# One pipeline for the gated linear part: GpSimd's products go to VectorE, the last level's to ScalarE

## The chip, the core and the metric

The kernel runs on one core of a Trainium2 chip. The metric is the device time of one execution in microseconds (us): before the change 2861.34, the median of three runs (2859.98 to 2864.64). A core has five engines that work in their own order and wait for each other by semaphores: PE (TensorE, matrix products into PSUM), VectorE (DVE), ScalarE (ACT), GpSimd (POOL) and SyncE (SP), which here only issues DMA transfers.

## What is computed

One layer of a streaming encoder: RMS norm of x, an input projection into eight parts, two mixers side by side, an output projection, a residual and a last norm. Sequence 2048, width 1024, everything in 32-bit floats. The change lies in the first mixer, a gated linear recurrence over 8 heads of 128 x 128, cut here to its core:

```
# hgrn2: S_t = diag(f_t) S_{t-1} + k_t i_t^T,  o_t = S_t^T q_t,  k = 1 - f (with a lower bound)
decay  = exp(b_t - b_s) for s <= t           # b: cumulative sum of log f inside a chunk
scores = einsum('bhtd,bhsd,bhtsd->bhts', q, k, decay)
o      = einsum('bhts,bhsv->bhtv', scores, i) + einsum('bhtd,bhdv->bhtv', q * exp(b), state)
state  = exp(b_last) * state + einsum('bhsd,bhsv->bhdv', k * exp(b_last - b), i)
o_a    = rms_norm(o) * silu(gate)
```

## The kernel before

The program runs in stages with a barrier between them: `condition`, `project`, `hgrn` (the gated linear part, the one that changes), `stick` (attention) and `output`. Inputs of `hgrn` lie in device memory as written by `project`: q (`gq`), f and k (`gf`) with the head's 128 channels on partitions and 2048 tokens on columns; values (`gi`) and gates (`gg`) with tokens on partitions. Its result goes to `o_scr`.

`hgrn` works on two heads at a time (e = 0, 1), a turn u; there are four turns, written as a loop of two (Fori i) with two turns inside. The decay between two tokens of a chunk of 128 is built by levels. At level s PE multiplies k and q for all blocks of tokens (L1016, halves of 64 tokens apart), and VectorE takes from the product those entries that are valid at that level into the tile `near`, with `copy_predicated` under a mask (L1147, 512 columns at a time, levels 0 to 5). Then q of each pair's later block is multiplied by the decay total of the earlier block (VectorE, L1153 at level 0 with f itself, L1160 at levels 1 to 7), and k of each earlier block by the total of the later one (GpSimd, L1101). The totals of pairs are themselves products, level by level (GpSimd, L1088). At level 6 ScalarE takes the entries (L1053, L1054), at level 7 it takes the quarter between the two halves of a chunk (L1061) and puts `near` into the score tile `sc` (L1073, L1074).

The tail follows, for both heads: PE transposes k (L1031) and ScalarE copies it to `kt` (L1064); PE multiplies `kt` by the values (L1034), and VectorE runs the recurrence of the state over the 16 chunks, one step of 128 columns after the other (L1170); PE makes the outputs from scores and values (L1036) and from q and state (L1038); ScalarE squares them (L1067), VectorE sums the squares (L1180) and multiplies the outputs by the gate (L1183) into `og`, which SyncE stores (L960). Then the next turn begins.

PSUM is eight banks, four per head (`ps[e][b]`), taken in turn by levels and tail (`HOME`, `TURN`). q has four buffers, the other inputs one per head of the pair. Each engine follows its own written order; waits are on counters (`mm_ready`, `bank_free`, `q_level`, `k_level`, `tot_ready`, `og_ready`). SyncE loads the next turn's q and f once level 0 and 1 of this turn are done, k once it is transposed, values and gates once the tail is done.

Of the kernel before, what the change touches and what calls it, by code (L numbers as in the profile page):

```python
# [22 lines left out]
ALU = mybir.AluOpType  # L23
# [3 lines left out]
P = 128  # L27
# [815 lines left out]
def hgrn(nc, io, keep, ahead, scr, o_scr):  # L843

    with ExitStack() as stack:  # L850
        m = Mem(nc, stack)
        HB = P // 2
        q = m.sb("hq", [P, 4, SEQ])
        f = m.sb("hf", [P, 2, SEQ])
        k = m.sb("hk", [P, 2, SEQ])
        val = m.sb("hi", [P, 2, TB, GD])
        gat = m.sb("hg", [P, 2, TB, GD])
# [4 lines left out]
        og = m.sb("hog", [P, 2, TB, GD])  # L862
        sqr = m.sb("hsqr", [P, 2, 512])
        near = m.sb("hnear", [P, 2, TB, HB])
        mask = m.sb("hmask", [P, NPRED, HB], I32)
        ps = [[m.ps(f"hps{e}{b}", [P, 512]) for b in range(4)] for e in range(2)]

        mask_in = m.sem("mask_in")
        q_in = [m.sem(f"q_in{s}") for s in range(4)]
        k_in = [m.sem(f"k_in{e}") for e in range(2)]  # L870
        f_in = [m.sem(f"f_in{e}") for e in range(2)]
        val_in = [m.sem(f"val_in{e}") for e in range(2)]
        gat_in = [m.sem(f"gat_in{e}") for e in range(2)]
        zeroed = m.sem("h_zeroed")
        placed = [m.sem(f"h_placed{e}") for e in range(2)]
        mm_ready = [m.sem(f"mm_ready{e}") for e in range(2)]
        bank_free = [[m.sem(f"bank_free{e}{b}") for b in range(4)] for e in range(2)]
        q_level = m.sem("q_level")
        k_level = m.sem("k_level")
        tot_ready = m.sem("tot_ready")  # L880
        sq_ready = m.sem("hsq_ready")
        red_ready = m.sem("hred_ready")
        st_step = m.sem("st_step")
        passed = m.sem("h_passed")
        og_ready = m.sem("og_ready")
        og_stored = [m.sem(f"og_stored{e}") for e in range(2)]
        n_two = GH // 4
        STEPS = 11
        KL = 2 * (NLEV - 1)
        T_, DS_, O_ = 8, 9, 10  # L890

        BANKS = [2 if s < NLEV - 1 else 4 for s in range(STEPS)]
        HOME = [2 * (s % 2) if s < NLEV - 1 else 0 for s in range(STEPS)]
        MM0 = [sum(BANKS[:s]) for s in range(STEPS + 1)]
        MB = MM0[STEPS]
        TURN = [[sum(HOME[x] <= b < HOME[x] + BANKS[x] for x in range(s)) for b in range(4)] for s in range(STEPS + 1)]

        def count(i, u, each, c):

            return i * (2 * each) + (u * each + c)  # L900
# [13 lines left out]
        def level_views(t, e, j, side):  # L914

            return t[:, e, :].rearrange("p (b s m) -> p b s m", s=2, m=1 << j)[:, :, side, :]

        def pair_tot(e, j, side):
            nb = SEQ >> (j + 1)
            one = tot_at(e, j).rearrange("p (b s) -> p b s", s=2)[:, :, side]  # L920
            return one.unsqueeze(2).to_broadcast([P, nb, 1 << j])

        with nc.Block() as block:
            @block.sync
            def _(sp):
                sp.sem_inc(og_stored[0], 16)
                sp.sem_inc(og_stored[1], 16)
                def load_qkf(i, u, first):
                    for e in range(2):
                        rows = bass.ds(i * (4 * P) + (2 * u + e) * P, P)  # L930
                        if u >= 2:

                            sp.wait_ge(mm_ready[e], count(i, u - 2, MB, MB))
                        if first:
                            sp.dma_start(k[:, e, :], scr["gf"][1][rows, :]).then_inc(k_in[e], 16)
                        sp.dma_start(q[:, 2 * (u % 2) + e, :], scr["gq"][0][rows, :]).then_inc(q_in[2 * (u % 2) + e], 16)
                        if e == 0 and not first:

                            sp.wait_ge(q_level, count(i, u - 1, 2 * NLEV, 4))
                            sp.wait_ge(k_level, count(i, u - 1, KL, 2))  # L940
# [942 lines left out]
```

## Time and profile before

| what | us |
|---|---|
| median of three runs | 2861.34 (2859.98 to 2864.64) |
| profiled execution, its own time | 2863.2 |
| its span in the trace | 2861.4 |
| the stage `hgrn`, from its first DMA issue to the next stage's first VectorE instruction | 1430.44 to 1784.06 |

The profile is one execution. Times are us from the start of the span unless marked ns. A row of the trace names the line of the kernel, the engine and the operation, output and inputs (partitions x columns), a count, and then the busy time and the mean duration of one in ns; behind the second bar is the time for which the engine idled just before, and what ended it ("<-"). A timeline row has start and length in us. "xN" behind a matrix product of 32-bit floats counts records, two for each product (one for a transpose). PEclk is the granted clock of TensorE as a share of full speed.

### The profile page before, as it was taken

What the parts mean: (1) busy time and instruction counts of PE and PEld (TensorE: products, weight loads), DVE (VectorE), ACT (ScalarE), POOL (GpSimd) and SP (SyncE); (2) the same over time, 40 slices, a digit from 0 to 9 for tenths busy, and PEclk for the clock granted to TensorE, in tenths of its full rate; (3) what the DMA queues carried; (4) which work ended last, traced back from release to release, by engine and by line L of the source; (5) the groups of instructions that cost most, each with busy time, mean ns of one, the idle gap of its engine ahead of it and who ended that gap; (6) DMA issues with size and microseconds to landing.
All of it is one profiled execution on the core that took longest, in us unless ns stands there. A gap on an engine that the chain in (4) does not pass through costs nothing. (4 is left out here: it accounts for less than half of the span.)

```text
span 2861.4 us, 56621 instructions
## 1 busy us (share of the span) xinstructions
PE 2638.2 (92%) x23456; PEld 2266.2 (79%) x23456; DVE 1870.4 (65%) x1898; ACT 1216.7 (43%) x1577; POOL 594.9 (21%) x389
## 2 busy tenths in 40 slices
PE   7899999999799999999957776999999999699998
PEld 6687888888587788888757676898988999578887
DVE  4755553555756554455378887999999999644443
ACT  5333333434233333333311222788888888411110
POOL 1522222222532222222175553000000000000000
PEclk9899999999899999999989999899999999899999
DMA  7335553333334553333255542233223210522221
GB/s 317 132 111 162 169 162 89 98 109 96 133 125 136 173 167 111 105 96 111 74 210 178 178 158 67 104 105 105 83 84 105 105 46 17 208 94 88 88 88 44
DMA packets 235380, 345.73 MB, mean 121 GB/s; under 512 B 10240, under 2 KB 174464, under 8 KB 216192
## 3 DMA queue, kind: packets, MB, share of 16 engines
q1 hardware_dynamic: 234688, 341.70, 36.7%
q8 instruction: 184, 3.01, 0.4%
q14 instruction: 60, 0.49, 0.1%
q10 hardware_dynamic: 448, 0.53, 0.1%
HBM read 220.55 MB, written 121.63 MB: 120 GB/s over the span
## 5 line engine op out<-in xcount | busy, mean ns | idle before, releaser
L592 PE MATMUL b_ps<-hc_hi,w 128*128 128x512 f32 x3584 | 931.9, 396 | 36.7 <-DVE u L735 16.9
L592 PEld LDWEIGHTS b_ps<-hc_hi,w 128*128 128x128 f32 x3584 | 668.2, 190 | 177.1 <-issue 23.7
L592 PE MATMUL b_ps<-hc_lo,w 128*128 128x512 f32 x1792 | 486.3, 394 | 0.0
L735 DVE TENSOR_TENSOR u<-b_ps,u 128x512 f32<-128x512 f32 x320 | 220.0, 688 | 347.9 <-PE b_ps L592 347.3
L592 PEld LDWEIGHTS b_ps<-hc_lo,w 128*128 128x128 f32 x1792 | 340.5, 190 | 73.7
L1485 DVE TENSOR_TENSOR_SCAN run<-akeep,later_row 128x1024 f32<-128x1024 f32 x144 | 320.5, 2266 | 3.1 <-ACT akeep L1454 3.1
L1454 ACT ACTIVATE akeep<-z_ps 128x1024 f32<-128x1024 f32 x272 | 279.5, 1029 | 74.8 <-PE z_ps L1367 74.4
L1485 DVE TENSOR_TENSOR_SCAN run<-akeep,run,later_row 128x1024 f32<-128x1024 f32 x128 | 293.0, 2330 | 9.7 <-ACT akeep L1454 9.5
L1444 ACT ACTIVATE wt<-t_ps 128x1024 f32<-128x1024 f32 x272 | 279.4, 1027 | 25.6 <-PE t_ps L1381 24.1
L391 POOL TENSOR_TENSOR w_sum<-w_raw 128x512 f32<-128x512 f32 x64 | 87.1, 1360 | 921.0 <-PE b_ps L592 521.8
L1397 PE MATMUL o_ps<-wt,ad 128*64 128x128 f32 x4352 | 268.2, 276 | 0.0
L1367 PE MATMUL z_ps<-ak,aq 64*128 64x512 f32 (+3 forms) x1920 | 242.7, 382 | 13.5 <-ACTq L1426 11.8
L1397 PEld LDWEIGHTS o_ps<-wt,ad 128*64 128x64 f32 x4352 | 235.6, 137 | 9.1
L1016 PE MATMUL hps<-hq,hk 128*64 128x64 f32 x3584 | 128.0, 235 | 90.9 <-DVE hq L1160 35.4
L1381 PEld LDWEIGHTS t_ps<-ident,run 64*128 64x128 f32 x4352 | 175.3, 140 | 41.9 <-issue 36.6
L1381 PE MATMUL t_ps<-ident,run 64*128 64x64 f32 x4352 | 195.7, 227 | 8.9 <-issue 8.9
L1367 PEld LDWEIGHTS z_ps<-ak,aq 64*128 64x128 f32 x1920 | 182.0, 191 | 24.6 <-issue 12.0
L1016 PEld LDWEIGHTS hps<-hq,hk 128*64 128x64 f32 x3584 | 120.8, 149 | 98.2 <-issue 87.0
L653 ACT ACTIVATE stt<-pt_ps 128x512 f32<-128x512 f32 x128 | 76.4, 599 | 224.3 <-PE pt_ps L609 220.1
L429 DVE TENSOR_TENSOR w<-w_sum,w 128x2048 fp32r<-128x2048 f32 x64 | 146.2, 2284 | 12.4 <-ACT w L418 12.2
L418 ACT ACTIVATE w<-w_sum 128x2048 fp32r<-128x2048 f32 x63 | 120.4, 1911 | 46.8 <-POOL w_sum L396 46.3
L1660 ACT ACTIVATE wo_raw<-wo_raw 128x1024 f32<-128x1024 f32 x16 | 17.0, 1060 | 283.8 <-DVE wo_raw L1735 283.8
(164 smaller groups left out, 3299.3 us busy)
## 6 DMA issues: line engine op xcount, KB each, us to landing
w_raw<-in_w_in SPq DMA_DIRECT2D x64, 1024.0 KB, 6.1
o<-s_o SPq DMA_DIRECT2D x16, 1024.0 KB, 5.9
h_raw<-in_w_ada SPq DMA_DIRECT2D x8, 1024.0 KB, 7.9
xg<-in_x SPq DMA_DIRECT2D x4, 2048.0 KB, 15.5
s_gq<-u SPq DMA_DIRECT2D x32, 256.0 KB, 4.8
s_gf<-u SPq DMA_DIRECT2D x32, 256.0 KB, 3.8
s_gk<-sg SPq DMA_DIRECT2D x32, 256.0 KB, 4.2
s_qhi<-sg SPq DMA_DIRECT2D x32, 256.0 KB, 4.6
```

What stands on the lines that cost most here:

```text
L391: nc.gpsimd.tensor_tensor(t[:, 3], raw[:, 1], raw[:, 0], ALU.subtract).then_inc(done, 1)
L418: nc.scalar.activation(pt["w_hi"][:, n % 2, a:b], w_source(pt, n, piece), ACT.Copy).then_inc(pt["w_high"], 1)
L429: nc.vector.tensor_tensor(pt["w_lo"][:, n % 2, a:b], w_source(pt, n, piece), pt["w_hi"][:, n % 2, a:b].bitcast(F32), ALU.subtract).then_in ...
L592: mm = nc.tensor.matmul(bank[:, :], wt[:, n % 2, j, k * P:(k + 1) * P], ht[:, j, k * 512:(k + 1) * 512], start=(j < 4 and c == 0), stop=(c ...
L735: nc.vector.tensor_tensor(dst, bank[:, :], add, ALU.add).then_inc(sum_ready, 1)
L1016: mm = nc.tensor.matmul(ps[e][b][h * HB:(h + 1) * HB, r * HB:(r + 1) * HB], k[:, e, half], q[:, 2 * u + e, half], start=True, stop=True)
L1367: mm = nc.tensor.matmul(z_ps[e][:, cols], q[rows, b, qp, toks], k[rows, b, kp, keys], start=(j == 0), stop=(j == 2))
L1381: mm = nc.tensor.transpose(t_ps[:, h * 512 + j * HQ:h * 512 + (j + 1) * HQ], src[rows, j * P:(j + 1) * P], keep["ident"][rows, rows])
L1397: mm = nc.tensor.matmul(o_ps[e * SD:(e + 1) * SD, cols], delta[:, b, k0 + j, e * SD:(e + 1) * SD], wt[:, (2 * n + e) % 4, :, (m0 + j) * HQ ...
L1444: nc.scalar.activation(wt[:, (2 * n1 + e) % 4, :, :], t_ps[:, :].rearrange("p (h n) -> p h n", h=2), ACT.Identity, scale=-1.0, bias=1.0).t ...
L1454: nc.scalar.activation(keepf[:, e, n % 2, :], z_ps[e][:, :], ACT.Sigmoid, scale=-SCALE).then_inc(keep_ready, 1)
L1485: nc.vector.tensor_tensor_scan(run[:, e, n % 2, :][:, ::-1], keepf[:, e, n % 2, :][:, ::-1], later[:, lo:lo + D][:, ::-1], start, ALU.mult ...
```

## The change

GpSimd has no work left in `hgrn`. VectorE multiplies both q and k at levels 1 to 6 and makes the totals; the last product (level 7, blocks of 64 tokens) is made by ScalarE, 16 activations of 64 columns with the total as scale per partition, once for k and once for q of each head (`whole_half`). Masked copies take both halves at once (1024 columns) at level 0 and only the later blocks (`later_blocks`) at levels 1 to 5. The squares are summed by ScalarE itself (`accum_out`), in four activations a bank, so VectorE's reductions go. The gated outputs are written over the values (`val`), and stored in halves; gates are loaded in four chunks per head through one buffer per head.

The order is one list of slots. In turn u the slots are levels 1 to 6 of pair u, then level 0 of pair u+1, then level 7 of pair u; in each slot, the tail of pair u-1 is run beside them in pieces: transposes T0 to T3, state products D0 to D3, outputs O0 to O3, by the list `AT`. After the last pair comes a turn with a tail alone. PSUM: two banks per head for levels (`lv`), two for the tail (`tl`); T, D and O pieces take the two in turn. q has six buffers, k four, `near` four. The loops (Fori) are gone: the program is written out.

```diff
+        q = m.sb("hq", [P, 6, SEQ])
+        k = m.sb("hk", [P, 4, SEQ])
+        gat = m.sb("hg", [P, 2, 4, GD])
+        sqr = m.sb("hsqr", [P, 4, GD])
+        near = m.sb("hnear", [P, 4, TB, HB])
+        lv = [m.ps(f"hlv{e}", [P, D]) for e in range(2)]
+        tl = [m.ps(f"htl{e}", [P, D]) for e in range(2)]
...
+        def slots(u):
+            if u == NU:
+                return [None] * 8
+            return [(u, s) for s in range(1, NLEV - 1)] + [(u + 1, 0) if u + 1 < NU else None, (u, NLEV - 1)]
...
+        PIECES = ["T0", "T1", "T2", "T3", "D0", "D1", "O0", "D2", "O1", "D3", "O2", "O3"]
+        AT = [("T0", "T1"), ("T2", "T3"), ("D0",), ("D1",), ("O0", "D2"), ("O1", "D3"), ("O2",), ("O3",)]
+        def bank_of(name):
+            return PIECES.index(name) % 2
...
             @block.sync
+                def load_f(u, e):
+                    if u >= 1:
+                        sp.wait_ge(mul_done[e], muls_through(u - 1, 1))
+                        sp.wait_ge(tot_ready[e], 7 * (u - 1) + 1)
+                    sp.dma_start(f[:, e, :], scr["gf"][0][rows_of(u, e), :]).then_inc(f_in[e], 16)
+                def load_k(u, e):
+                    if u:
+                        sp.wait_ge(lv_ready[e], INDEX[u - 1, 0] + 1)
+                    if u >= 2:
+                        sp.wait_ge(tl_ready[e], pieces_through(u - 2, "T3"))
+                    sp.dma_start(k_of(u, e), scr["gf"][1][rows_of(u, e), :]).then_inc(k_in[e], 16)
+                def load_gat(u, e, b):
+                    if u or b:
+                        sp.wait_ge(og_ready[e], 4 * u + b)
+                    sp.dma_start(gat[:, e], chunks(scr["gg"][0], 4 * b, 4, u, e)).then_inc(gat_in[e], 16)
+                def load_val(u, e, a):
+                    if u >= 1:
+                        sp.wait_ge(og_stored[e], 16 * (2 * (u - 1) + a + 1))
+                    sp.dma_start(val[:, e, 8 * a:8 * a + 8], chunks(scr["gi"][0], 8 * a, 8, u, e)).then_inc(val_in[a][e], 16)
...
             @block.tensor
+                def turned(u, e, b):
+                    if b < 2:
+                        pe.wait_ge(ends_done[e], 2 * u + 1)
+                        if u:
+                            pe.wait_ge(og_ready[e], 4 * (u - 1) + b + 3)
+                    else:
+                        pe.wait_ge(kt_ready[e], 4 * u + b - 1)
...
+                def outputs(u, e, b):
+                    if b == 0:
+                        pe.wait_ge(placed[e], u + 1)
+                        pe.wait_ge(ends_done[e], 2 * u + 2)
+                    pe.wait_ge(st_step[e], 15 * u + min(4 * b + 4, 15))
+                    if 1 <= b <= 2:
+                        pe.wait_ge(og_ready[e], 4 * u + b)
...
+                for u in range(NU + 1):
+                    for n, here in enumerate(slots(u)):
+                        for e in range(2):
+                            if u and n >= 2:
+                                tail(u - 1, e, AT[n])
+                            if here:
+                                level(*here, e)
+                            if u and n < 2:
+                                tail(u - 1, e, AT[n])
...
             @block.scalar
+                def place(u, e):
+                    act.wait_ge(lv_ready[e], INDEX[u, 7] + 1)
...
+                    nc.scalar.activation(whole[0:HB, :, HB:P], src[0:HB, :, :], ACT.Copy).then_inc(lv_free[e], 1)
+                    whole_half(u, e, True)
+                    act.wait_ge(lv_free[e], INDEX[u, 6] + 1)
+                    nc.scalar.activation(whole[0:HB, :, 0:HB], near_of(u, e)[0:HB], ACT.Copy)
+                    nc.scalar.activation(whole[HB:P, :, HB:P], near_of(u, e)[HB:P], ACT.Copy).then_inc(placed[e], 1)
+                def whole_half(u, e, of_k):
+                    act.wait_ge(tot_ready[e], 7 * u + 6)
+                    j = NLEV - 2
+                    t, one = (k_of(u, e), 0) if of_k else (q_of(u, e), 1)
+                    for c in range(TB):
+                        part = t[:, c * P + one * HB:c * P + (one + 1) * HB]
+                        by = tot_at(e, j)[:, 2 * c + 1 - one:2 * c + 2 - one]
+                        ins = nc.scalar.activation(part, part, ACT.Copy, scale=by)
+                    ins.then_inc(ends_done[e], 1)
...
+                    for r in range(4):
+                        n = (2 * u + e) * TB + 4 * b + r
+                        sq = nc.scalar.activation(sqr[:, r, :], quad(e, bank_of(f"O{b}"))[:, r * P:(r + 1) * P], ACT.Square,
+                                                  accum_out=keep["stats"][:, n:n + 1])
...
+                            for name in (AT[n] if u else ()):
+                                if name[0] == "T":
+                                    turned(u - 1, e, int(name[1]))
+                                elif name[0] == "O":
+                                    squares(u - 1, e, int(name[1]))
+                            if u and n == 1:
+                                whole_half(u - 1, e, False)
+                            if here and here[1] == NLEV - 2:
+                                side(u, e)
+                            elif here and here[1] == NLEV - 1:
+                                place(u, e)
-            @block.gpsimd
...
             @block.vector
+                        qq, kk = one_side(q_of(u, e), j, 1), one_side(k_of(u, e), j, 0)
+                        nc.vector.tensor_tensor(qq, qq, pair_tot(e, j, 0), ALU.mult).then_inc(mul_done[e], 1)
+                        nc.vector.tensor_tensor(kk, kk, pair_tot(e, j, 1), ALU.mult).then_inc(mul_done[e], 1)
+                    if s < NPRED:
...
+                            dst, which, src = (later_blocks(v, s - 1) for v in (dst, which, src))
+                        nc.vector.copy_predicated(dst, which, src).then_inc(lv_free[e], 1)
+                    if s < NLEV - 1:
+                        total(u, e, s + 1)
...
+                def gated(u, e, b):
+                    dve.wait_ge(gat_in[e], 16 * (4 * u + b + 1))
+                    dve.wait_ge(sq_ready, 8 * u + 2 * b + e + 1)
+                    nc.vector.tensor_tensor(val[:, e, 4 * b:4 * b + 4, :], quad(e, bank_of(f"O{b}")).rearrange("p (c n) -> p c n", c=4),
+                                            gat[:, e], ALU.mult).then_inc(og_ready[e], 1)
...
+                for u in range(NU + 1):
+                    for n, here in enumerate(slots(u)):
                         for e in range(2):
+                            if here:
+                                level(*here, e)
+                            if u:
+                                tail(u - 1, e, AT[n])
```

## Rows read from the trace of the kernel before

**Rows 1.** The page, busy time of each engine over the span.
```profile
PE 2638.2 (92%) x23456; PEld 2266.2 (79%) x23456; DVE 1870.4 (65%) x1898; ACT 1216.7 (43%) x1577; POOL 594.9 (21%) x389
```

**Rows 2.** Busy time by window: PE, PEld, DVE, ACT, POOL, clock, DMA share, GB/s.
```profile
1431.00:1780.00 349.00, 242.20 (x4704) 232.57 (x4704) 286.57 (x348) 74.84 (x144) 189.09 (x112) 0.93 0.46 156
```

**Rows 3.** Timeline of VectorE: the stage's first copy, last turn's first, last product.
```profile
1440.92 0.74 DVE L1147 COPY_PREDICATED hnear<-hmask,hps 128x512 f32<-128x512 int32 x1 [3.82 <-PE hps L1016]
...
1698.20 1.33 DVE L1147 COPY_PREDICATED hnear<-hmask,hps 128x512 f32<-128x512 int32 x2 [0.42 <-DVE hog L1183]
...
1777.96 0.68 DVE L1183 TENSOR_TENSOR hog<-hps,hg 128x512 f32<-128x512 f32 x1
```

**Rows 4.** Timeline of GpSimd and VectorE, two places in the stage.
```profile
1452.45 3.81 POOL L1101 TENSOR_TENSOR hk<-hk,hf 128x1024 f32<-128x1024 f32 x1 [9.49 <-PE hps L1016]
1454.75 2.60 DVE L1160 TENSOR_TENSOR hq<-hq,hf 128x1024 f32<-128x1024 f32 x1
...
1665.25 2.16 POOL L1101 TENSOR_TENSOR hk<-hk,htot 128x1024 f32<-128x1024 f32 x1 [0.69 <-PE hps L1028]
1665.57 2.93 DVE L1160 TENSOR_TENSOR hq<-hq,htot 128x1024 f32<-128x1024 f32 x1
```

**Rows 5.** Groups by line, VectorE, whole span.
```profile
L1160 DVE TENSOR_TENSOR hq<-hq,htot 128x1024 f32<-128x1024 f32 x48 | 100.6, 2116 | 5.2 <-PE hps L1016 2.6 <-PE hps L1028 2.6
L1147 DVE COPY_PREDICATED hnear<-hmask,hps 128x512 f32<-128x512 int32 x96 | 66.5, 736 | 19.0 <-PE hps L1016 14.6 <-issue 3.6 <-DVE hog L1183 0.8
L1711 DVE TENSOR_TENSOR o<-o,stats 128x1024 f32<-128x1024 f32 x32 | 37.5, 1215 | 2.2 <-DMA o<-s_o 2.2
L1153 DVE TENSOR_TENSOR hq<-hq,hf 128x2048 f32<-128x2048 f32 x8 | 18.2, 2273 | 0.0
```

**Rows 6.** Timeline of VectorE: one of the groups of four state steps.
```profile
1508.66 1.50 DVE L1170 SCALAR_TENSOR_TENSOR hst<-hst,htot,hps 128x128 f32<-128x128 f32 x4 [0.29 <-PE hps L1034]
```

**Rows 7.** Timeline of PE: one level, one head's transposes, state products of two heads.
```profile
1642.41 2.08 PE L1016 MATMUL hps<-hq,hk 128*64 128x64 f32 x64 [0.96 <-DVE hq L1160]
...
1665.87 1.96 PE L1031 MATMUL hps<-ident,hk 128*128 128x128 f32 x16 [0.79 <-DVE hq L1160]
...
1505.78 6.86 PE L1034 MATMUL hps<-hi,hkt 128*128 128x128 f32 x60
```

**Rows 8.** ScalarE: groups by line, then three rows of its timeline.
```profile
L222 ACT ACTIVATE h_raw<-xt_ps,shift,mul 128x512 f32<-128x512 f32 x16 | 10.8, 814 | 9.1 <-DVE mul L296 9.1
L1064 ACT ACTIVATE hkt<-hps 128x512 f32<-128x512 f32 x32 | 16.1, 628 | 0.1
L1073 ACT ACTIVATE hsc<-hnear 64x1024 f32<-64x1024 f32 x8 | 8.5, 1058 | 0.6
L213 ACT ACTIVATION_READ_ACCUMULATOR junk<-xg 128x1 f32 x16 | 3.1, 193 | 0.0
...
1489.90 0.37 ACT L1053 ACTIVATE hnear<-hps 32x256 f32<-32x256 f32 x1 [62.35 <-PE hps L1016]
1490.29 0.38 ACT L1054 ACTIVATE hnear<-hps 32x256 f32<-32x256 f32 x1
...
1503.09 4.03 ACT L1064 ACTIVATE hkt<-hps 128x512 f32<-128x512 f32 x8
```

**Rows 9.** DMA issues: count, KB each, median us from issue to landing.
```profile
s_gi<-stt SPq DMA_DIRECT2D x32, 256.0 KB, 4.5
...
hg<-s_gg SPq DMA_DIRECT2D x8, 1024.0 KB, 9.0
```

**Rows 10.** Timeline of PE behind its longer waits in the stage.
```profile
1438.69 3.68 PE L1016 MATMUL hps<-hq,hk 128*64 128x64 f32 x64 [13.50 <-DMA hq<-s_gq]
1447.05 5.31 PE L1016 MATMUL hps<-hq,hk 128*64 128x64 f32 x128 [4.68 <-issue]
...
1537.12 6.26 PE L1016 MATMUL hps<-hq,hk 128*64 128x64 f32 x128 [6.00 <-DVE hq L1153]
```

**Rows 11.** Busy time by window, columns as in rows 2.
```profile
1438.00:1443.00 5.00, 3.68 (x64) 3.50 (x64) 1.23 (x2) 0.00 (x0) 1.89 (x1) 0.50 1.00 421
```

More of the change, by code:

```diff
@@ L890, in hgrn @@
[L890 to L900, printed above, removed]
+        zeroed = m.sem("h_zeroed")
@@ new lines, in tail @@
+                def tail(u, e, names):
+                    for name in names:
+                        {"T": turned, "D": step, "O": outputs}[name[0]](u, e, int(name[1]))
+                for e in range(2):
+                    level(0, 0, e)
+                for u in range(NU + 1):
+                    for n, here in enumerate(slots(u)):
+                        for e in range(2):
+                            if u and n >= 2:
[4 more added lines that the diff above has]
+                                tail(u - 1, e, AT[n])
@@ new lines, in steps @@
+                def steps(u, e, b):
+                    dve.wait_ge(tl_ready[e], pieces_through(u, f"D{b}"))
+                    if b == 0:
+                        dve.wait_ge(tot_ready[e], 7 * (u + 1))
+                    decay = decay_at(u, e)
+                    for r in range(4):
+                        c = 4 * b + r
+                        if c == TB - 1:
+                            break
+                        if c:
+                            dve.wait_ge(st_step[e], 15 * u + c)
+                        nc.vector.scalar_tensor_tensor(state[:, e, c + 1, :], state[:, e, c, :], decay[:, c:c + 1],
+                                                       quad(e, bank_of(f"D{b}"))[:, r * P:(r + 1) * P], ALU.mult, ALU.add).then_inc(st_step[e], 1)
@@ new lines, in gated, with tail @@
+                def gated(u, e, b):
[3 more added lines that the diff above has]
+                                            gat[:, e], ALU.mult).then_inc(og_ready[e], 1)
+                def tail(u, e, names):
+                    for name in names:
+                        if name[0] == "D":
+                            steps(u, e, int(name[1]))
+                    for name in names:
+                        if name[0] == "O":
+                            gated(u, e, int(name[1]))
@@ L1189, in stick @@
+                for e in range(2):
+                    level(0, 0, e)
+                for u in range(NU + 1):
+                    for n, here in enumerate(slots(u)):
+                        for e in range(2):
+                            if here:
+                                level(*here, e)
+                            if u:
+                                tail(u - 1, e, AT[n])
 def stick(nc, io, keep, ahead, scr, o_scr):
```

434 lines of the change are left out of this document (188 added, 246 removed).

## Prediction

> **What bounds the kernel now.** Start with the busy line of the page [rows 1]: PE is busy for 92% of the span, but that is an average, and the change touches one stage. So next read the busy time of each engine inside that stage, 1431 to 1780 us [rows 2]. There PE has 242 of 349 us, ScalarE 75, VectorE 287: VectorE is the fullest. Its timeline [rows 3] gives the frame: first masked copy at 1440.92, the last of four turns (two heads each) from 1698.20 to 1778.64, 80.4 us; the four stand one behind the other.
>
> Are VectorE's 287 us work? Put a product of q beside the GpSimd product of k that runs at that time [rows 4]. GpSimd's at 1452.45 ends at 1456.26; VectorE's, begun at 1454.75, ends at 1457.35, 1.09 us later. GpSimd's at 1665.25 ends at 1667.41; VectorE's, begun at 1665.57, ends at 1668.50, again 1.09 later, though it is booked with 2.93. A product with two SBUF inputs stands until GpSimd's is over and then needs about 1.1 us. The mean of 2.12 over 48 of them, and of 1.22 for a 128x1024 product in a stage where GpSimd is idle, say the same [rows 5]. Some 0.9 us of each of 56 (8 more stand in level 1), about 50 of the 287 us, is waiting for GpSimd.
>
> **The change, part by part.** From here VectorE is counted from start to start, 0.08 us under the duration, as its rows overlap.
>
> *All of GpSimd's multiplications go to VectorE, the last level's to ScalarE.* Per head VectorE now has:
> - 12 products 128x1024 (q and k, levels 1 to 6) at 1.13: 13.6 us.
> - The first product, 128x2048: 2.19.
> - Masked copies: before 12 of 512 columns at about 0.64; now one of 1024 in level 0 (1.2), and in levels 1 to 5 the later blocks alone, 512 columns: 5 x 0.64. Together 4.4 us. Should a strided PSUM read not halve the copy, it is 5 x 0.5 more per head, 20 in all; the stride-2 product at 1454.75 [rows 4] needed no more than a dense one, so I take the half.
> - The totals of pairs, 1024 to 16 columns: 1.13, and 1.7 for the six small ones by 0.15 us and 1.04 ns a column (the line through 1.22 at 1024 and 2.27 at 2048): 2.8 us.
> - 15 state steps: four last 1.50, with 0.3 ahead of them [rows 6]: 6.6 us.
> - 4 gated products at 0.60 (0.68 long [rows 3]): 2.4 us. The reductions behind the squares are gone.
>
> That is 32.0 us a head, 256 us in all. 96 products at 1.09 or 1.22 would move it by -4 or +9.
>
> *PE* per turn: 16 level steps of 2.08, transposes 3.9, and at 0.114 us a record (60 in 6.86) 60 records of state and 124 of output products [rows 7]: 58 us, under VectorE's 64. In a slot it fits too: output bank, state bank and level are 1.8 + 0.9 + 2.1 = 4.8 us for one head, while VectorE has 4.5 to 5.5 for the other. At the sixth level, the shortest, I count 0.8 us of idling per turn.
>
> *The edge of a turn.* k can be transposed only after its last scaling, now on ScalarE: 16 activations of 64 columns with a pointer as scale, for each half (of q, of k) of each head. The trace has none such. Copies of 512 columns start 0.504 apart (eight in 4.03); those with two pointers keep ScalarE busy for 10.8 us in 16, 0.675 each: 0.085 a pointer. Between 512 and 1024 columns the slope is (1058 - 628)/512 = 0.84 ns a column. So from below 0.504 + 0.085 - 448 x 0.84/1000 = 0.21. From above the nearest short activation: 0.39 from start to start [rows 8]. I take 0.24, close to the line of the longer rows: 3.9 us a half (3.4 to 6.2).
>
> The page "ScalarE: Activation LUTs" of the Trainium skill, section "What ACT_TABLE_LOAD costs", gives an activation 186 ns and 0.833 ns a column, 93 ns more for a pointer, and an overlap of 93 with its neighbour: 0.24 us here. But its "Rules for kernel authors" send products to VectorE and budget 0.3 us plus the columns for each activation; by that a half would cost 5.6, and it speaks against this edit. No row here shows which holds at 64 columns.
>
> Count from A, where VectorE ends level 0 of the next pair's first head. PE is through with the second head's level 0 some 1.4 us before A, then makes the first head's fourth output bank and its last level: 2.4 after A. ScalarE: copy (1.06), k half: 7.6; two more copies: 9.8; four squares of 128 columns, each with a readout of 0.19 [rows 8], 1.7 together: 11.5; then the second head's copy and k half: 16.5. PE works in order and stands at that head's transposes until then, ends them at 17.8, and behind them comes level 2: 19.9. VectorE meanwhile has the second head's level 0 (5.2), two gated products (1.2) and level 1 twice (7.0), so is done at 13.4. It idles 6.7 us, and 0.7 more a little later, when ScalarE scales q ahead of the second head's transposed copies: 7.4. The last gate chunk hides in it: loaded from 5.2 on, when the buffer comes free, and with 4.5 us for 256 KB [rows 9] there at 9.7. The first edge, with no tail ahead of it, I count 6 us, the two others 7.4.
> PE stands for 5 us there. Behind a wait of 6.00 us 128 records took 6.26 us instead of 4.2, and behind 13.5 us 64 took 3.68 instead of 2.08 [rows 7, 10], at a granted clock of 0.50 [rows 11], the lower level. I add 1.5 per edge.
>
> *Start.* q and k of the first head come as before, at 1438.69; level 0 takes 3.68 [rows 10], VectorE begins at 1442.6. The second head's come at 1447.05 as before: VectorE idles 2.9.
>
> *The last tail stands alone.* Counted in the same way from the end of the last sixth level: the second head's last level at 9.5, its k half 20, its transposed copies (behind the first head's q half) 30, state steps 31 to 36, then four rounds of output bank, squares and gated product, each of which needs a bank that the one before frees and a gate chunk of its own: 38, 43, 48, 52 for the first head and 55.1 for the second. VectorE works 20.4 of it, idles 34.7. PE is sparse there; about 10 us of it lie on this chain, and would double at the lower clock: 5 more.
>
> *Sum.* 1442.6 + 256 + 2.9 (start) + 20.8 + 4.5 (edges, clock) + 2.4 (sixth levels) + 39.7 (tail) = 1768.9 against 1778.64, 9.8 less. The last store is half as long: 1 us. So 11 less than the profiled run's 2863.2 (span 2861.4): 2852; the median shown is 1.9 lower: **2850**.
>
> *DMA.* SyncE's queue waits for f at level 1 and for k at the tail's last transposes; behind them stand the tail's gate chunks, first needed two slots later. The value halves wait for the stores that free them, one slot past level 6, and are needed some 20 us later. I cost all this at nothing; without that cover a landing of 9 us (a 1 MB gate's [rows 9]) would come in per turn.
>
> **Rivals.**
> 1. *ScalarE's scalings decide (slower).* At 0.39 us a half takes 6.2, 2.35 more. Two halves lie on each edge's path, 5 us x 3; four on the last tail, 9: 24 us more, 2874. For it: PE stands in order behind them. Against: the start-to-start rows. It decides from 0.31 us on: 24 us for 0.15 is 1.6 per 0.01, and 11 are to be eaten.
> 2. *Gate chunks come late.* At 9.0 us, as the 1 MB loads, instead of 4.5: three rounds of the last tail are 4 to 5 us later, 2863. Against: a quarter of the size.
> 3. *The edges hide.* Scalings at 0.21, PE's clock kept (4.5 + 5), and an edge 3.7 shorter: 2850 - 9.5 - 11 = 2830.
> 4. *A product costs VectorE 2.1 us by itself.* 96 of them 0.95 longer: 2940. The equal 1.09 behind both GpSimd ends [rows 4] all but excludes it.
>
> **How the numbers follow.** Forecast 0.59, rival 1 0.15, rival 2 0.08, rival 3 0.17, rival 4 0.01. A measurement here tells about 0.2%, 5.7 us, from no change. The forecast's own range is 2838 to 2864 (product bounds, clock loss none to double): of its 0.59, 0.48 are faster and 0.11 the same. Rival 3 is faster (0.17); rivals 1 and 2 hold 0.09 of the same, and with rival 4 0.15 slower. Faster 0.65, same 0.20, slower 0.15. The range, 2830 to 2874, reaches to rivals 1 to 3 at their values.
>
> **What would show it.** Right: no GpSimd work after 1431; products of q and k at 1.2 us; VectorE busy for about 260 us in the stage; three gaps of 6 to 9 us in VectorE, each ended by PE's level 2 behind transposes that waited for ScalarE; 55 to 60 us from the last sixth level to the last gated product. Wrong: products above 1.4, masked copies of 512 columns above 1.0, scalings above 0.31 us from start to start, VectorE waiting for gates in mid-turn, or PE the fuller engine.

## The result and the profile after

The changed kernel takes **2833.38 us** (median of four runs, 2830.23 to 2835.32) against 2862.99 of the kernel before on the same chip: ratio **0.9897**, 95% interval 0.9882 to 0.9911, so 29.6 us less. The forecast was 2850: right direction, inside the range, but 11 us of gain where 30 came.

The page, busy time of each engine over the span, after:

```profile
PE 2646.7 (93%) x23456; PEld 2269.7 (80%) x23456; DVE 1841.6 (65%) x1915; ACT 1289.8 (46%) x2017; POOL 405.8 (14%) x277
```

PE has the same records as in [rows 1]; GpSimd (POOL) lost 189 us of work, ScalarE gained 73. The windows (columns as in [rows 2]): first the stage, then VectorE's time from its first product to its last, cut where each next turn begins, then two short stretches for the clock.

```profile
1431.00:1762.00 331.00, 258.27 (x4733) 243.23 (x4735) 258.83 (x369) 149.95 (x586) 0.00 (x0) 0.91 0.51 173
...
1440.52:1491.64 51.12, 34.64 (x928) 33.06 (x930) 47.35 (x52) 2.35 (x4) 0.00 (x0) 0.86 0.61 218
1491.64:1558.19 66.55, 55.64 (x1104) 52.27 (x1100) 59.97 (x87) 33.64 (x122) 0.00 (x0) 0.95 0.33 117
1558.19:1628.10 69.91, 61.07 (x1176) 57.42 (x1176) 62.24 (x92) 36.96 (x146) 0.00 (x0) 0.98 0.53 183
1628.10:1697.50 69.40, 58.99 (x1112) 55.47 (x1112) 62.21 (x92) 36.95 (x146) 0.00 (x0) 0.98 0.32 93
1697.50:1750.52 53.02, 38.37 (x328) 36.77 (x328) 18.06 (x43) 38.11 (x166) 0.00 (x0) 0.87 0.70 226
...
1564.00:1580.00 16.00, 12.02 (x226) 11.27 (x226) 10.49 (x11) 14.62 (x53) 0.00 (x0) 1.00 0.70 203
1720.00:1730.00 10.00, 8.20 (x55) 8.00 (x55) 3.81 (x12) 9.87 (x37) 0.00 (x0) 0.79 0.99 387
```

GpSimd has nothing left in the stage. A turn of 80.4 us became one of 70, with VectorE at work for 62 of it. Over the whole stage PE is now as full as VectorE (258.27 and 258.83 us). VectorE's costs by line, and ScalarE's scalings:

```profile
L1222 DVE TENSOR_TENSOR hk<-hk,htot 128x1024 f32<-128x1024 f32 x40 | 48.6, 1215 | 0.0
L1221 DVE TENSOR_TENSOR hq<-hq,htot 128x1024 f32<-128x1024 f32 x40 | 48.6, 1214 | 4.2 <-PE hlv L1062 4.0
L1248 DVE SCALAR_TENSOR_TENSOR hst<-hst,htot,htl 128x128 f32<-128x128 f32 x120 | 41.4, 347 | 18.0 <-PE htl L1089 14.9
L1233 DVE COPY_PREDICATED hnear<-hmask,hlv 128x512 f32<-128x512 int32 x40 | 37.4, 935 | 0.0
...
L1205 DVE TENSOR_TENSOR htot<-htot 128x512 f32<-128x512 f32 (+5 forms) x48 | 16.1, 336 | 0.0
...
L1158 ACT ACTIVATE hk<-hk,htot 128x64 f32<-128x64 f32 x128 | 31.4, 337 | 0.0
```

Products take 1.21 us, as forecast, and no longer the 2.12 of [rows 5]. VectorE's timeline: the first product, copies of level 1 and of level 3, the waits at the second and the third edge, and the last tail with its state steps. (The edges are the places where one turn passes into the next; there are three.)

```profile
1440.52 2.29 DVE L1214 TENSOR_TENSOR hq<-hq,hf 128x2048 f32<-128x2048 f32 x1 [5.14 <-PE hlv L1062]
...
1455.72 1.27 DVE L1233 COPY_PREDICATED hnear<-hmask,hlv 128x512 f32<-128x512 int32 x1
...
1471.11 0.67 DVE L1233 COPY_PREDICATED hnear<-hmask,hlv 128x512 f32<-128x512 int32 x1
...
1574.73 0.69 DVE L1254 TENSOR_TENSOR hi<-htl,hg 128x512 f32<-128x512 f32 x1 [5.51 <-ACT hsqr L1172]
...
1644.62 0.69 DVE L1254 TENSOR_TENSOR hi<-htl,hg 128x512 f32<-128x512 f32 x1 [5.51 <-ACT hsqr L1172]
...
1711.79 0.69 DVE L1254 TENSOR_TENSOR hi<-htl,hg 128x512 f32<-128x512 f32 x1 [7.90 <-ACT hsqr L1172]
1724.41 1.50 DVE L1248 SCALAR_TENSOR_TENSOR hst<-hst,htot,htl 128x128 f32<-128x128 f32 x4 [11.93 <-PE htl L1089]
1727.37 5.74 DVE L1248 SCALAR_TENSOR_TENSOR hst<-hst,htot,htl 128x128 f32<-128x128 f32 x16 [1.46 <-PE htl L1089]
...
1746.48 0.69 DVE L1254 TENSOR_TENSOR hi<-htl,hg 128x512 f32<-128x512 f32 x1 [3.71 <-DMA hg<-s_gg]
...
1749.83 0.69 DVE L1254 TENSOR_TENSOR hi<-htl,hg 128x512 f32<-128x512 f32 x1 [0.49 <-DMA hg<-s_gg]
```

The last gated product ends at 1750.52; before it was 1778.64 [rows 3]. That is 28.1 of the 29.6 us of span, and 1.8 of it lies ahead of the stage (its first memset begins at 1428.94 instead of 1430.78). Behind the stage 1.5 us more are saved. So the stage itself, from its first memset to the end of its last gated product, went from 347.9 to 321.6 us: 26.3 us less.

VectorE's waits in the stage (what waited, total, times, longest):

```profile
DVE hi L1254 <- ACT hsqr L1172: 20.2, 4, 7.9
...
DVE hi L1254 <- DMA hg<-s_gg: 10.0, 5, 3.7
...
DVE hq L1221 <- PE hlv L1062: 8.0, 7, 2.9
```

What ends the 5.51 us at the edge is seen in ScalarE's timeline of that moment:

```profile
1566.48 1.02 ACT L1144 ACTIVATE hsc<-hlv 64x1024 f32<-64x1024 f32 x1 [0.86 <-PE hlv L1059]
1567.40 3.92 ACT L1158 ACTIVATE hk<-hk,htot 128x64 f32<-128x64 f32 x16
1571.22 1.04 ACT L1147 ACTIVATE hsc<-hnear 64x1024 f32<-64x1024 f32 x1
1572.28 1.05 ACT L1148 ACTIVATE hsc<-hnear 64x1024 f32<-64x1024 f32 x1
1573.36 0.28 ACT L1172 ACTIVATE hsqr<-htl 128x128 f32<-128x128 f32 x1
...
1574.51 1.01 ACT L1144 ACTIVATE hsc<-hlv 64x1024 f32<-64x1024 f32 x1
1575.41 3.93 ACT L1158 ACTIVATE hk<-hk,htot 128x64 f32<-128x64 f32 x16
```

The second head's squares stand behind the first head's copies and k half. PE's timeline shows what the second k half releases, and that its standing is cut in two; the last row is the same level at the third edge.

```profile
1575.57 2.08 PE L1062 MATMUL hlv<-hq,hk 128*64 128x64 f32 x64 [2.25 <-ACT hsc L1144]
1579.39 1.09 PE L1076 MATMUL htl<-ident,hk 128*128 128x128 f32 x8 [1.74 <-ACT hk L1158]
1580.42 2.08 PE L1062 MATMUL hlv<-hq,hk 128*64 128x64 f32 x64
...
1645.47 3.57 PE L1062 MATMUL hlv<-hq,hk 128*64 128x64 f32 x64 [2.24 <-ACT hsc L1144]
```

### The profile page after: what moved, and what is told of

It reads as the page before. It is cut to its first block and busy times, and to the rows that moved or that the text cites. A ratio compares the mean times of both kernels' runs of the same rounds, so it can differ in the third digit from the quotient of the medians.

```text
span 2831.8 us, 56392 instructions
## 1 busy us (share of the span) xinstructions
PE 2646.7 (93%) x23456; PEld 2269.7 (80%) x23456; DVE 1841.6 (65%) x1915; ACT 1289.8 (46%) x2017; POOL 405.8 (14%) x277
## 5 line engine op out<-in xcount | busy, mean ns | idle before, releaser
L1537 ACT ACTIVATE wt<-t_ps 128x1024 f32<-128x1024 f32 x272 | 279.3, 1027 | 24.2 <-PE t_ps L1474 22.7
L1062 PE MATMUL hlv<-hq,hk 128*64 128x64 f32 x3584 | 126.6, 234 | 40.1 <-DMA hq<-s_gq 18.1
L1062 PEld LDWEIGHTS hlv<-hq,hk 128*64 128x64 f32 x3584 | 119.1, 148 | 47.6 <-issue 19.7
```

The costliest lines, as they stand in the source:

```text
L1062: mm = nc.tensor.matmul(out[h * HB:(h + 1) * HB], kk[:, half], qq[:, half], start=True, stop=True)
L1537: nc.scalar.activation(wt[:, (2 * n1 + e) % 4, :, :], t_ps[:, :].rearrange("p (h n) -> p h n", h=2), ACT.Identity, scale=-1.0, bias=1.0).t ...
```

## The experiments

Each was timed in five rounds beside the kernel before (2861.6 to 2863.7 us, by chip); a ratio is to that kernel. Diffs are against the changed kernel; where a run needed another counter, k's and q's loads share theirs.

What lies ahead of the stage is the same code in every run, yet the stage begins anywhere between 1423.67 us (e3) and 1431.88 us (e1) of the profiled executions, and what follows its last gated product takes 1079.5 to 1085.7 us. So two whole times can differ by several us that no edit made. The table sets the stage itself beside them: from its first memset to the end of the last gated product, in the one profiled execution of each kernel. How much a stage differs from execution to execution is not known.

| kernel | us | against the changed kernel | stage begins | stage, us | against the changed kernel |
|---|---|---|---|---|---|
| before | 2862.99 | +29.6 | 1430.78 | 347.9 | +26.3 |
| changed | 2833.38 | | 1428.94 | 321.6 | |
| e1 | 2849.46 | +16.1 | 1431.88 | 333.5 | +11.9 |
| e2 | 2893.42 | +60.0 | 1426.09 | 382.0 | +60.4 |
| e3 | 2818.81 | -14.6 | 1423.67 | 310.8 | -10.8 |
| e4 | 2825.12 | -8.3 | 1423.81 | 316.4 | -5.2 |
| e5 | 2869.26 | +35.9 | 1428.96 | 358.7 | +37.1 |
| e6 | 2830.55 | -2.8 | 1425.84 | 320.1 | -1.5 |
| e7 | 2856.06 | +22.7 | 1427.03 | 340.9 | +19.3 |
| e8 | 2842.45 | +9.1 | 1428.44 | 331.1 | +9.5 |
| e9 | 2841.12 | +7.7 | 1428.47 | 330.0 | +8.4 |
| e10 | 2843.40 | +10.0 | 1430.94 | 330.1 | +8.5 |
| c1 | 2817.21 | -16.2 | 1424.26 | 308.1 | -13.5 |
| c2 | 2828.33 | -5.1 | 1428.20 | 315.0 | -6.6 |
| c3 | 2814.09 | -19.3 | 1426.06 | 306.3 | -15.3 |
| c4 | 2816.11 | -17.3 | 1427.33 | 303.7 | -17.9 |

**Which half of the change gains?** *e1*: the k products of levels 1 to 6 go back to GpSimd, the pipeline stays.

```diff
+            @block.gpsimd
...
+                            nc.gpsimd.tensor_tensor(kk, kk, pair_tot(e, j, 1), ALU.mult).then_inc(k_done[e], 1)
...
-                        nc.vector.tensor_tensor(kk, kk, pair_tot(e, j, 1), ALU.mult).then_inc(mul_done[e], 1)
```

> The changed kernel, but the products of k at levels 1 to 6 (48 of 128x1024) are GpSimd's again; the pipeline, the totals on VectorE and ScalarE's last scalings stay. Theory A (a VectorE product with two SBUF inputs stands while GpSimd works, so taking the work off GpSimd is what the change lives on): the q products grow from 1.2 to about 2 us or more, VectorE's busy time does not fall by the 54 us that leave it, and the time is 2840 to 2870 against 2833 of the changed kernel. Theory B (the overlap of tail and levels is what the change lives on, and an engine more only helps): VectorE loses 54 us of work, PE with 58 us a turn becomes the bound, and the time is 2800 to 2825.

Measured 2849.46, ratio 0.9951 (0.9936 to 0.9966): theory A, though the q products grew to 1.6 us and not to 2; the totals behind them took the rest. By line:

```profile
L1237 DVE TENSOR_TENSOR hq<-hq,htot 128x1024 f32<-128x1024 f32 x40 | 63.8, 1596 | 1.6 <-PE hlv L1065 1.5
L1221 DVE TENSOR_TENSOR htot<-htot 128x512 f32<-128x512 f32 (+5 forms) x48 | 54.4, 1134 | 0.0
...
L1205 POOL TENSOR_TENSOR hk<-hk,htot 128x1024 f32<-128x1024 f32 x40 | 96.6, 2418 | 80.1 <-PE hlv L1065 80.1
```

VectorE gave away 48 products and got nothing for it: its totals of pairs now take 1134 ns instead of 336, its q products 1596 instead of 1214, and in the window 1431:1762 it is busy for 265.8 us instead of 258.8 (the stage of e1 ends 3 us behind that window). Its rows stretch while GpSimd multiplies.

*e2*: every product stays where the change put it, but the tail runs alone behind its pair's levels.

```diff
-                for u in range(NU + 1):
-                    for n, here in enumerate(slots(u)):
...
+                for u in range(NU):
+                    for here in slots(u):
+                        for e in range(2):
+                            if here:
+                                level(*here, e)
+                    for n in range(8):
+                        for e in range(2):
+                            tail(u, e, AT[n])
```

> The changed kernel without the overlap: each pair's tail runs alone, after the levels of its pair (level 0 of the next pair still ahead of it); all products stay on VectorE and ScalarE. Theory B (the overlap carries the gain): a tail alone takes 53 us from the sixth level, 35 of them idle on VectorE, of which the next pair's level 0 covers 9; against 5.5 to 6.5 us of idling at an edge that is some 20 us more for each of three turns, 2890 to 2905, slower than the kernel before. Theory A (GpSimd out of the way carries it): VectorE's work per turn is 62 us and the old tail idled only about 8 us a turn, so about 2840, near the changed kernel.

2893.42, ratio 1.0113 (1.0095 to 1.0131): theory B, slower than before. One of its waits:

```profile
DVE hst L1249 <- PE htl L1089: 86.8, 26, 19.1
```

In the changed kernel that wait is 14.9 us. Without the overlap the change is 60 us longer and a loss; with it, but with k's products left on GpSimd (e1), it gains 14 us against before; with both, 30. No run moves the products alone, in the order and with the tail of the kernel before: what they are worth there is not shown.

**What is ScalarE's chain worth?** *e5* makes each scaling in two activations of 32 columns, which lengthens a half from 3.92 to 6.9 us.

```diff
-                        ins = nc.scalar.activation(part, part, ACT.Copy, scale=by)
+                        for x in (part[:, 0:HB // 2], part[:, HB // 2:HB]):
+                            ins = nc.scalar.activation(x, x, ACT.Copy, scale=by)
```

> Each of ScalarE's scalings of 64 columns is made as two of 32: a half takes about 32 x 0.21 = 6.8 us instead of 3.9. It prices rival 1 of the prediction. Theory A (two halves lie on each edge's path, three to four on the last tail): 2.9 to 5 us per edge, 9 to 11 in the tail, 2852 to 2860. Theory B (the edges have slack for them): at most 5 us more, 2838.

2869.26, ratio 1.0024 (1.0015 to 1.0032), is above A's range: its mechanism at a higher price, 36 us for 3.0 us a half, 12 per us where rival 1 had 10 (24 for 2.35). *e3* goes the other way: k's last scaling becomes one VectorE product per head (*e4*: q's as well).

```diff
...
-                    whole_half(u, e, True)
...
                     if s == NLEV - 1:
...
+                        nc.vector.tensor_tensor(kk, kk, pair_tot(e, j, 1), ALU.mult).then_inc(mul_done[e], 1)
                         return
```

> One part undone: the last scaling of k is one VectorE product of 128x1024 per head again (8 x 1.13 = 9 us more work on VectorE), ScalarE keeps that of q. Theory A (ScalarE's chain sets the edges and the last tail): the second head's squares and transposes come 4 to 8 us earlier; VectorE's wait of 5.5 us at an edge shrinks to about 2, less 2.3 of new work, and the last tail loses 7: 2820 to 2826. Theory B (VectorE's work decides, the waits at the edges are made by gate loads or PE and only move): 2842.

> The other half undone too: the last scalings of k and q are both VectorE products (16 x 1.13 = 18 us more than the changed kernel), ScalarE has none. Theory A (k's half sets the edges, q's is nearly hidden and costs only in the last tail): against the run with k alone on VectorE (2819) 9 us more work, of which some 4 come back in the last tail: 2822 to 2826. Theory B (ScalarE's chain decides with either half, all of it should go): 2810 to 2817.

e3 2818.81, ratio 0.9847 (0.9832 to 0.9863); e4 2825.12, 0.9877 (0.9862 to 0.9893): theory A for both, e3 a little below its range. VectorE's waits for the squares, e5 and then e3 (20.2 us in the changed kernel):

```profile
DVE hi L1255 <- ACT hsqr L1173: 35.1, 6, 11.3
```

```profile
DVE hi L1260 <- ACT hsqr L1171: 5.7, 2, 4.4
```

k's scaling stands on the path from the last level to the next pair's level 2: VectorE has 9.8 us more work (8 x 1.22), and the kernel is 14.6 us shorter, the stage 10.8; the rest lies ahead of the stage, where nothing was changed. Moving q's as well makes it 6.3 us longer again (the stage 5.6): its 9.8 us of VectorE's time cost more than they free.

*e9* makes both heads' last squares ahead of the first head's copies and k half.

```diff
+                            if u and n == 7:
+                                if e == 0:
+                                    for x in range(2):
+                                        squares(u - 1, x, 3)
...
```

> The changed kernel, with ScalarE making the squares of both heads' last output bank ahead of the first head's place and scalings. Theory A (the wait of 5.5 us at each edge is ended by the squares, but the path is ScalarE's chain of copies and halves to PE's transposes and level 2): VectorE no longer waits for the squares, waits for PE's level a little later instead, 2829 to 2835 us. Theory B (the squares' place in ScalarE's order alone costs the edge): three edges some 5 us shorter, 2817 to 2820.

2841.12, ratio 0.9926 (0.9913 to 0.994). Both numbers missed; A's mechanism, with a loss of 8 us (in the stage as well). Waits:

```profile
DVE hst L1253 <- PE htl L1089: 24.5, 8, 17.9
DVE hq L1226 <- PE hlv L1062: 17.0, 11, 4.5
...
DVE hi L1259 <- ACT hsqr L1172: 10.2, 4, 4.1
```

The wait for the squares halves (20.2 to 10.2), those for PE's state products and levels grow by 9.6 and 9.0: counted from A, the first k half starts at 7.6 us instead of 4.6. The squares end the edge's wait; the k halves are the path.

**Why are the state steps shorter?** The kernel before had, behind each group of four, a wait of VectorE for its own last step and a signal to PE. *e10* puts the two back, with a counter that nobody waits for.

```diff
+                        if r == 3 or c == TB - 2:
+                            dve.wait_ge(st_step[e], 15 * u + c + 1)
+                            nc.vector.sem_inc(st_free[e], 1)
```

> The changed kernel, with the signal of the kernel before put back: after each group of four state steps VectorE waits for its own last step and raises a counter (that nobody waits for). Theory A (the gaps of 0.3 us between groups come from this wait and signal, and leaving it out was a gain of the change that the forecast's 6.6 us a head kept in): 32 gaps of 0.3 us come back, 24 of them in full turns, 7 to 10 us more, 2840 to 2843 us, with rows of VectorE waiting for its own state step. Theory B (the gaps came from PE's state bank being late, which the overlap has ended): no more than 2 us, 2833 to 2835.

2843.4 (2835.76 to 2848.44), ratio 0.9928 (0.9913 to 0.9942): 10 us more, the stage 8.5, theory A. Its timeline:

```profile
1524.55 1.52 DVE L1248 SCALAR_TENSOR_TENSOR hst<-hst,htot,htl 128x128 f32<-128x128 f32 x4
1526.31 1.23 DVE L1221 TENSOR_TENSOR hq<-hq,htot 128x1024 f32<-128x1024 f32 x1 [0.24 <-DVE hst L1248]
```

0.24 of idling and the lost overlap of 0.08 make 0.32 a group, times 32 groups 10 us. The wait alone is not it: ahead of every further step of a group VectorE also waits for its own last step, and four steps of 0.347 take 1.50, so 0.04 each. e10 does not part the wait from the signal behind it. The waits of the kernel before had said so for 24 of its groups:

```profile
DVE hst L1170 <- DVE hst L1170: 6.3, 24, 0.3
```

**Why are two of the five masked copies not halved?** Those of levels 1 and 2, with blocks of one and two tokens, take 1.27, the others 0.67. *e6* packs the masks dense (and has two gate buffers per head, for the gate waits of the last tail; to make room, the squares go into `kt`); *e7* lets PE multiply only the later blocks' columns, so that the copy's source in PSUM is dense; *e8* lays out `near` so that its target runs over 16 floats or more.

```diff
 e6:
-                    sp.dma_start(gat[:, e], chunks(scr["gg"][0], 4 * b, 4, u, e)).then_inc(gat_in[e], 16)
+                    sp.dma_start(gat[:, e, b % 2], chunks(scr["gg"][0], 4 * b, 4, u, e)).then_inc(gat_in[b % 2][e], 16)
...
-        masks.append((t // b == s // b + 1) & (s // b % 2 == 0))
+        masks.append(((t // b == s // b + 1) & (s // b % 2 == 0))[:, later])
...
 e7:
+                                cols, dst = qq[:, half], out
+                                if s:
+                                    cols = one_side(cols, s - 1, 1)
+                                    dst = lv[e][:, c * HB // 2:(c + 1) * HB // 2]
...
 e8:
-        near = m.sb("hnear", [P, 4, TB, HB])
+        near = m.sb("hnear", [P, 4, HB, TB])
...
+                        turn = "p c n -> p n c" if s == 0 else "p c b m -> p b m c"
+                        dst, which, src = (v.rearrange(turn) for v in (dst, which, src))
```

> The changed kernel with two gate buffers per head, each chunk asked for one product earlier; to make room the squares go into the part of kt that is done with, and the mask holds the later blocks' columns side by side. In the last tail VectorE waits 5.7 us for gate chunks, at an edge only where it waits for squares anyway: 5 us less, 2828, if the mask's stride has no price. If the masked copies of levels 1 and 2 take 1.27 us because of the mask's stride, they fall to 0.7 and 8 us more go: 2820.

> At levels 1 to 6 PE multiplies only the later blocks' columns of q (32 instead of 64 per half chunk, read with their stride), and puts them side by side into one PSUM bank; the masked copies read PSUM densely, mask and target stay strided. Theory PSUM (the strided PSUM read is why the copies of levels 1 and 2 take 1.27 us instead of 0.67): VectorE loses 8 to 9 us of work, 2822 to 2826 with what PE's shorter levels give at the edges. Theory SBUF (mask or target stride): copies stay at 1.27, 2830 to 2834.

> The changed kernel with `near` laid out token by token, the 16 chunks side by side, so that a masked copy of the later blocks writes runs of 16 floats or more at every level; its source in PSUM is then read in steps of 64 floats. Theory A (the 1.27 us of the copies of levels 1 and 2 come from writing runs of one or two floats): copies of levels 1 to 5 at 0.67 us each, mean 0.67 instead of 0.94, VectorE 8 x 2 x 0.6 = 9.6 us less, 2824 us. Theory B (they come from the source's or the mask's steps): no copy is shorter, levels 3 to 5 rise to 1.27 as well, 8 x 3 x 0.6 = 14 us more, 2848.

| run | us | ratio | copy of 512 columns, mean ns |
|---|---|---|---|
| changed kernel | 2833.38 | 0.9897 (0.9882 to 0.9911) | 935 |
| e6 | 2830.55 | 0.9894 (0.988 to 0.9909) | 937 |
| e7 | 2856.06 | 0.9977 (0.9964 to 0.9989) | 939 |
| e8 | 2842.45 | 0.9927 (0.9913 to 0.9941) | 723 |

The mask's steps (e6) and the source's (e7) are not it, nor both together (c2 below: 942 ns); with e8's target no copy is above 0.75. So the target is what is left, but e8 also walks mask and source in the other order, and its inner runs of 16 are not told apart from the runs that are written. It is a price of the masked copy: level 1's products of q and k write single floats too and take 1.22, as at every level.

The second gate buffer ends VectorE's waits for gate chunks (10.0 us before), but those for the squares grow from 20.2 to 28.2. It is worth 1.5 us of stage here, and 2.7 and 2.6 in the two pairs below (c1 against e3, c4 against c3); the whole times do not tell it apart from none. But e7 and e8 miss their times. e8, by line:

```profile
L1235 DVE COPY_PREDICATED hnear<-hmask,hlv 128x512 f32<-128x512 int32 x40 | 28.9, 723 | 0.0
...
L1147 ACT ACTIVATE hsc<-hnear 64x1024 f32<-64x1024 f32 x8 | 15.7, 1966 | 0.0
L1148 ACT ACTIVATE hsc<-hnear 64x1024 f32<-64x1024 f32 x8 | 15.5, 1944 | 0.1
```

VectorE has 8.5 us less, but ScalarE's two copies from `near`, read in steps of 16 floats, take 1.95 instead of 1.05, and they stand in the chain between the two k halves. That this ate the gain and 9 us more is argued from the chain; c3 below bears it out. For e7, two windows, two of PE's levels in its timeline, and a wait:

```profile
1440.00:1690.00 250.00, 221.07 (x3974) 211.22 (x3974) 210.51 (x279) 103.73 (x382) 0.00 (x0) 0.80 0.43 144
...
1460.00:1480.00 20.00, 19.55 (x364) 19.29 (x362) 19.02 (x23) 0.00 (x0) 0.00 (x0) 0.50 0.82 283
```

```profile
1508.51 2.06 PE L1066 MATMUL hlv<-hq,hk 128*64 128x32 f32 x64
...
1590.06 3.63 PE L1066 MATMUL hlv<-hq,hk 128*64 128x32 f32 x64
```

```profile
DVE hq L1225 <- PE hlv L1066: 24.1, 22, 4.5
```

Half the columns leave a level at 2.06 us, and the granted clock of these 250 us falls to 0.80 (0.94 in the changed kernel). In 1460 to 1480 it is 0.50, the lower of the two levels (1.2 GHz), where the changed kernel has 0.88; about 1590 a level takes 3.63. VectorE's waits for PE's levels grow from 8.0 to 24.1 us, most of the 19.3 that the stage is longer. No run has the fewer columns at the old clock, so that the clock is all of it is not shown.

**Do the remedies add up?** *c2* is e3 with e6 and e7, *c1* e3 with e6, *c3* e3 with e8, *c4* e3 with e6 and e8.

> Put together: k's last scaling on VectorE, two gate buffers, packed mask, PE with the later columns alone. If the three act in different places (edges and tail, tail, VectorE's work), 14 + 5 + 8 us less than the changed kernel's 2833: 2806. If the copies keep their 1.27 us: 2814.

> Both remedies at once: k's last scaling one VectorE product per head, and two gate buffers per head (masks packed). Theory A (the gate waits of the last tail and ScalarE's chain are different pieces of the path): the gains add, 2815 to 2818 us. Theory B (what the second gate buffer gains is hidden once ScalarE's chain is shorter): as with k's scaling alone, 2819 to 2822.

> k's last scaling on VectorE and `near` laid out token by token. Theory A (VectorE's work sets the stage's length, and short runs in the target cost the copies): 2818.8 - 9.6 = 2809 us. Theory B (source steps cost them): 2818.8 + 14 = 2833.

> k's last scaling on VectorE, `near` laid out token by token, two gate buffers per head: the three remedies together. Theory A (they lie on different pieces of the path): 2814.1 - 1.6 = 2812.5 us, 2810 to 2814. Theory B (the gate waits hide something else as late): 2814 to 2818, not told apart from the version without the second buffer.

c2 2828.33, ratio 0.9877 (0.9861 to 0.9893), missed, with the clock at 0.86 in 1440 to 1690; c1 2817.21, 0.9847 (0.9833 to 0.986), in theory A's range but not told apart from e3; **c3 2814.09, 0.9832 (0.9816 to 0.9848)**, nearer to theory A, with half its gain; c4 2816.11, 0.984 (0.9827 to 0.9853), theory B by its time. With k's scaling on VectorE, ScalarE's slower copies have left the path and e8's layout gains instead of losing: 4.7 us under e3 (the stage 4.5), of 8.5 of VectorE's work. By the median c3 is the shortest, 19 us under the changed kernel; by the stage c4 is, 17.9 us under it. e3, c1, c3 and c4 overlap in their intervals.

## Why the prediction fell short

The prediction's frame held: VectorE bounds the middle of a turn, GpSimd's multiplications cost VectorE's time, and ScalarE's k halves rule the edges. Sizes of its sum failed: the state steps first, then the allowance for the clock. Its end of the stage, 1768.9, is 18.4 us late: 6.2 of that in VectorE's work, 6.2 in idling at the turns, 4.7 in the last tail, and 2.1 in an earlier start, which is within the spread of starts above. From first product to last, in its own terms:

| term | forecast | measured |
|---|---|---|
| VectorE begins | 1442.6 | 1440.52 |
| work | 256 | 249.8 |
| idle for the second head's inputs (first window) | 2.9 | 3.8 |
| idle of turns 1, 2, 3 (edge, clock, sixth levels) | 8.3, 9.7, 9.7 | 6.6, 7.7, 7.2 |
| idle of the last tail | 39.7 | 35.0 |
| end of the last gated product | 1768.9 | 1750.5 |

(Measured idle is length less VectorE's busy time in the five windows from 1440.52 to 1750.52.)

- **State steps, "with 0.3 ahead of them: 6.6 us".** This step failed most: 41.4 over eight heads is 5.2. The gap was taken from a row of the kernel before [rows 6] as part of the operation, though the change drops the wait and the signal that make it. (That row puts its gap down to PE; 24 others go down to VectorE's own step.) Of 11.2 us, e10 puts 8.5 (the stage) to 10 (the times) down to these two.
- **Clock, "I add 1.5 per edge" and "5 more".** Of these 9.5 us, hardly more than 1.4 was paid. At the second edge PE stood 2.25 and 1.74 us, not 5 in one piece, and the granted clock in 1564 to 1580 was 1.00. At the third it was 0.50 in 1646 to 1649, and a level took 3.57 us instead of 2.08; yet VectorE's wait was 5.51 us at both, so the level was not on the path. At the first, the last level took 3.48 instead of 2.08 just ahead of ScalarE's chain, and 1.4 of that edge's 6.6 may be the clock's. In the tail it was 0.50 from 1711 to 1724, but ScalarE, which the chain waits for, went on without a pause from 1710.4 to 1730.4, and idle there is 35.0, the forecast's 34.7 without the allowance. In e7, where the lower level lasted longer, the kernel was 23 us longer.
- **Edges, 6 + 7.4 + 7.4 us.** The chain was right nearly to the microsecond: counted from A (1562.77) the squares were forecast to end at 11.5 and ended at 11.8, the second k half 16.5 and 16.6, level 2 19.9 and 19.7. Wrong was what VectorE does meanwhile: it cannot make the second head's gated product before those squares, so it stands for 5.51 us there and makes level 1 behind it (8.0 us, not 7.0, for its dearer copies), while PE reaches level 2. The second wait, at q's half, did not show.
- **Masked copies, 5 x 0.64.** Right for three of five; levels 1 and 2 cost 1.08 from start to start, 6 us more in all. I had bounded this by a strided PSUM read; e7 excludes that, and e6, c2 and e8 leave the target's short runs.
- **Products 1.13, totals 2.8, gated 0.60:** right (the totals 1.0 us less in all: the prediction's own line gives the six small ones 1.5 a head from start to start, not 1.7). **Scalings 0.24, 3.9 a half:** 3.92, so rival 1's condition was not met. The Trainium skill's section "What ACT_TABLE_LOAD costs" of the page "ScalarE: Activation LUTs" gave an estimate of 0.24 and the trace agrees with it; the budget of 0.3 us plus the columns in its "Rules for kernel authors" (an estimate of 5.6 a half) is too high here.
- **Rivals.** Rival 2 came in part: VectorE waits 10.0 us for gate chunks in the last tail, but without these waits (e6) the stage is only 1.5 us shorter. Rival 3, at 2830, was nearest, in part by luck: its "PE's clock kept" came true but for that 1.4, its shorter edges in part, its scalings at 0.21 not; the rest of the way is the state steps, which it did not have. Rival 4 is excluded by the 1.21 us.
- **Signs.** Of the signs of being wrong one came, masked copies above 1.0, and PE came level with VectorE. Of the signs of being right, no wait of 6 to 9 us was ended by level 2, and the last tail took 53.0 us, not 55 to 60.
- **Not settled:** why executions differ ahead of the stage and behind it. The 1.8 and 1.5 us gained there lie within that spread, so they are not shown to be the change's.

## What to carry to other kernels

Before a row's gap is carried into a forecast as part of an operation, look in the code for a wait and a signal between its instances, and in the diff whether they stay. When a wait is ended by one instruction, ask what else is as late: putting the squares first lost 8 us, and taking k's scaling off the chain behind them gained 10.8 in the stage. A remedy on the bounding engine (a new layout, fewer columns) pays only if the engine that has to read the layout isn't on the path (e8 and c3), and PE's granted clock is to be read again behind it (e7). Where only one stage was changed, compare that stage beside the whole time: here the parts that no edit touched differ by several us.

## What the runs showed that was not expected

- A masked copy of 128x512 whose target runs over one or two floats takes 1.27 to 1.33 us, over four floats and more 0.67 to 0.75; steps in its mask or PSUM source made no difference. A product of 128x1024 that writes single floats takes the same 1.22 as a denser one.
- ScalarE's copies read in steps of 16 floats took 1.95 us instead of 1.05 (64x1024), and written in such steps 1.05 instead of 0.59 (32x512).
- Products with 32 moving columns took as long as with 64 (2.06 and 2.08 us per 64 records), and in that run the granted clock fell from 0.94 to 0.80 over 250 us.
- VectorE waiting for its own last instruction and then raising a counter costs about 0.3 us; the wait without the signal, ahead of its next step, costs some 0.04.
